# PEER query projection: tokens stationary, 512 weight columns moving, queries transposed afterwards

## The chip, the cores and the metric

One core of a Trainium2 chip runs the whole program. The metric is the device time of one execution in microseconds, the median over runs.

## The reference, cut to what matters

The model has two layers over 128 context and 512 latent tokens, all in fp32. Each layer ends in PEER: queries for 8 heads with two halves of 128, scores against 128 sub-keys per half, two rounds of top 16, and 16 experts per head and token, of which each has a row of 1024 in `peer_u` and in `peer_v`.

```python
q = (xb @ p['peer_w_q']).reshape(TOKEN_BLOCK, PEER_HEADS, 2, PEER_HALF)
s = jnp.einsum('thpd,pnd->thpn', q, p['peer_sub_keys'], preferred_element_type=jnp.float32)
sv, si = lax.top_k(s, PEER_TOPK)
cand = (sv[:, :, 0, :, None] + sv[:, :, 1, None, :]).reshape(TOKEN_BLOCK, PEER_HEADS, PEER_TOPK * PEER_TOPK)
...
act = jax.nn.gelu(jnp.einsum('thkd,td->thk', p['peer_u'][eid], xb, preferred_element_type=jnp.float32))
return jnp.einsum('thk,thkd->td', (gate * act).astype(xb.dtype), p['peer_v'][eid])
```

## The kernel before

The tokens are cut into five blocks of 128: block 0 is the context, 1 to 4 are latent. For each layer every block goes through an input step and an attend-and-route step (`step_attend_route`), and its experts are worked off in the step of a later block, beside that block's own work. A step ends in a barrier of all engines. Of the ten attend-and-route steps the very first has no experts beside it; six carry eight heads of experts (blocks 2, 3 and 4 of both layers), two carry four (block 1), and one carries five (block 0 of the second layer).

One head of experts is 16 `u` rows and 16 `v` rows per token. GpSimd gathers each by an indirect DMA (512 KB) into one of 16 slots (8 in `ring`, 8 in the upper part of `W`), in a fixed order, as soon as the row 16 places before it is used. VectorE multiplies and sums the `u` rows (L601) and every second `v` row (L611). The other `v` rows are added on TensorE (L569), by a matmul with a diagonal matrix that ScalarE makes of the token's weight (L543); four diagonals are kept. VectorE makes the weights of a head (L594) when ScalarE has applied the gelu (L536).

The order on each engine is written out by hand. `rows(share)` works off expert rows up to `share` 256ths of the step's rows, and all engines call it with the same list of shares: `TAIL` up to the end of the attention part, `ROUTE[0..4]` for the route phase, and `before(i)`, which lies halfway to `ROUTE[i]`. Nothing is reordered, so an engine that waits in `rows` holds what stands behind it.

In the route phase x2, transposed, lies in `hT` (128 features by 8 x 128 tokens). The query weights come in four pieces of 512 columns (`w_q`, 2 MB each, two buffers in `W`; SP loads piece c when `q_done` reaches c - 1). For each piece TensorE makes the queries already transposed: for each of four groups of 128 columns, eight matmuls over the features, with the weights stationary and the 128 tokens moving (L1217), into bank 2 or 3. After two of the four groups come the sub-key scores of the piece before (L1207) and the rows up to `before(i)`; behind the piece come the rows up to `ROUTE[i]`. ScalarE makes the diagonals of `before(i)`, then copies the queries from PSUM to `qsel` (L1280), then makes those of `ROUTE[i]`; it also copies the scores to `scores` (L1273). VectorE waits for these (`sc_sb`, L1424) and routes the piece: the searches for the top 16 (`top16`, first instruction L1402), the sums of pairs, and so on, with expert rows in between.

Of the kernel before, what the change touches and what calls it, by code (L numbers as in the profile page):

```python
# [15 lines left out]
P = 128  # L16
DEPTH, D = 2, 1024
KD = D // P
# [15 lines left out]
PH, PK, TOPK = 8, 128, 16  # L34
# [93 lines left out]
def build(nc, a):  # L128
    es = ExitStack()
    with es:  # L130
# [5 lines left out]
        def sem(name):  # L136
            s = es.enter_context(nc.semaphore(name))
            sems.append(s)
            return s
# [17 lines left out]
        ident = sb("ident", [P, P])  # L157
# [3 lines left out]
        hT = sb("hT", [P, KD, P])  # L161
# [88 lines left out]
        scores = toep[:, :, :].rearrange("p h (g n) -> p (h g) n", n=PK)  # L250
        scores2 = xa[:, 0:4 * PK].rearrange("p (g n) -> p g n", n=PK)
        onehot = xa[:, 4 * PK:8 * PK].rearrange("p (s j) -> p s j", j=TOPK)
        cand = big[:, 1792:2304].rearrange("p (h n) -> p h n", h=2)
        cand2 = big[:, 2304:2816].rearrange("p (h n) -> p h n", h=2)
        qsel = bc[:, 0:2, :].rearrange("p a (g t) -> p (a g) t", t=P)
# [14 lines left out]
        def bank(i, n=512, parts=P):  # L270
            return ps[0:parts, i * 512:i * 512 + n]
# [63 lines left out]
        x2T_sb = sem("x2T_sb")  # L335
        q_done = sem("q_done")
        q_sb = sem("q_sb")
        sc_done = sem("sc_done")
        sc_sb = sem("sc_sb")
        cent_done = sem("cent_done")  # L340
# [712 lines left out]
        def step_attend_route(L, b, context, weights, E):  # L1053
# [14 lines left out]
            def before(i):  # L1068

                return ((ROUTE[i - 1] if i else TAIL[-1]) + ROUTE[i]) // 2  # L1070
# [31 lines left out]
            with nc.Block() as block:  # L1102
# [40 lines left out]
                def _(pe):  # L1143
# [51 lines left out]
                    rows(TAIL[3])  # L1195
                    pe.wait_ge(x2T_sb, 1)

                    def sub_key_scores(i):

                        if i == 0:  # L1200
                            pe.wait_ge(piece_in[Q_PIECES], 16)
                        pe.wait_ge(q_sb, i + 1)
                        if i >= 2:

                            pe.wait_ge(sc_sb, i - 1)
                        for g in range(4):
                            last = pe.matmul(bank(i % 2)[:, g * P:(g + 1) * P], qsel[:, 4 * i + g, :], skT[:, g % 2, :], start=True, stop=True)  # L1207
                        last.then_inc(sc_done, 1)

                    for i in range(Q_PIECES):  # L1210
                        pe.wait_ge(piece_in[i], 16)
                        if i >= 2:

                            pe.wait_ge(q_sb, i - 1)
                        for g in range(4):
                            for k in range(KD):
                                last = pe.matmul(bank(2 + i % 2)[:, g * P:(g + 1) * P], w_q[i][:, k, g * P:(g + 1) * P], hT[:, k, :],  # L1217
                                                 start=(k == 0), stop=(k == KD - 1))
                            if g == 1:
                                if i >= 1:  # L1220
                                    sub_key_scores(i - 1)
                                rows(before(i))
                        last.then_inc(q_done, 1)
                        rows(ROUTE[i])
                    sub_key_scores(Q_PIECES - 1)
                    rows(ROUTE[4])
# [3 lines left out]
                def _(act):  # L1230
# [39 lines left out]
                    act.copy(x2e[:, :], ob[:, :])  # L1270
                    def scores_to_sb(i):
                        act.wait_ge(sc_done, i + 1)
                        act.copy(scores[:, 4 * i:4 * i + 4, :], bank(i % 2).rearrange("p (g n) -> p g n", n=PK)).then_inc(sc_sb, 1)  # L1273

                    for i in range(Q_PIECES):
                        if i >= 1:
                            scores_to_sb(i - 1)
                        rows(before(i))
                        act.wait_ge(q_done, i + 1)
                        act.copy(qsel[:, 4 * i:4 * i + 4, :], bank(2 + i % 2).rearrange("p (g t) -> p g t", t=P)).then_inc(q_sb, 1)  # L1280
                        rows(ROUTE[i])
                    scores_to_sb(Q_PIECES - 1)
                    rows(ROUTE[4])
# [351 lines left out]
```

## Time and profile before

| | us |
|---|---|
| median of three runs | 4991.21 (4990.64 to 4997.98) |
| profiled execution | 5015.05 |
| its span | 5013.1 |
| VectorE busy | 3491.5 (70%) |
| TensorE busy | 2958.2 (59%) |
| GpSimd busy | 2870.0 (57%) |
| ScalarE busy | 630.6 (13%) |

The span runs from the first to the last instruction of one profiled execution. The shares of busy time are means over steps with different limits; which engine sets the time of a stage is read from that stage, by the waits and by the table of busy time by stretch. PE is TensorE's matmuls, PEld its weight loads, DVE is VectorE, ACT is ScalarE, POOL is GpSimd, SP is SyncE. An fp32 matmul appears as two records, a transpose as one. The end of a matmul record is modelled and includes its drain, so that the distance between starts is what a stream costs. PEclk is the granted TensorE clock: 1.00 is 2.4 GHz, 0.50 is 1.2 GHz.

### The profile page before, as it was taken

The page shows a single profiled execution, that of the slowest core. Times are in us where ns is not written, and L with a number is a line of the kernel's source. Part 1 is how long each engine was busy: PE and PEld are TensorE (multiplying, and loading weights), DVE is VectorE, ACT ScalarE, POOL GpSimd, SP SyncE. Part 2 cuts the span into 40 slices and gives each one's busy share as a digit, 9 for nine tenths or more (in the row PEclk, how much of TensorE's full clock was granted, in tenths as well). Part 3 has the DMA queues.
Part 4 walks back from the last instruction along what each step waited for, and adds up shares of the span by engine and source line. Part 5 has one row for each costly group of instructions (what it writes and reads, how often), then busy time and mean ns, then how long its engine had stood idle before and what let it go on. Part 6 is the DMA issues. An engine that isn't in the chain of part 4 may idle for free. (4 is left out here: it accounts for less than half of the span.)

```text
span 5013.1 us, 34961 instructions
## 1 busy us (share of the span) xinstructions
PE 2958.2 (59%) x9560; PEld 1554.6 (31%) x9560; DVE 3491.5 (70%) x7207; ACT 630.6 (13%) x1581; POOL 2870.0 (57%) x2857
## 2 busy tenths in 40 slices
PE   7648765465365555657564677645644653654454
PEld 1433343233133222412332334333322331332111
DVE  1265567787787967863578555687797787878775
ACT  0100120120120111100110012112101201211000
POOL 1226655476577557654664565536665765765775
PEclk8778877688688778878777886777787876877677
DMA  8457698799899899989897878869998998998998
GB/s 333 168 206 257 237 344 332 295 387 393 310 408 383 316 381 389 367 338 366 336 374 259 309 249 322 301 219 411 388 349 351 392 380 318 409 389 292 390 403 329
DMA packets 431201, 1676.99 MB, mean 335 GB/s; under 512 B 52160, under 2 KB 60416, under 8 KB 418928
## 3 DMA queue, kind: packets, MB, share of 16 engines
q0 software_dynamic: 370528, 1353.39, 71.0%
q1 hardware_dynamic: 60480, 321.37, 16.3%
q8 instruction: 78, 1.28, 0.1%
q14 instruction: 115, 0.94, 0.1%
HBM read 1653.47 MB, written 27.39 MB: 335 GB/s over the span
## 5 line engine op out<-in xcount | busy, mean ns | idle before, releaser
L569 PE MATMUL ps<-ring,diag 128*128 128x512 f32 x1456 | 852.0, 729 | 753.0 <-ACT diag L543 651.2
L499 POOL DMA_INDIRECT ring<-in_peer_v,eid_s x728 | 753.0, 1034 | 577.3 <-PE ps L569 318.0
L499 POOL DMA_INDIRECT ring<-in_peer_u,eid_s x728 | 800.5, 1100 | 331.8 <-issue 165.3
L601 DVE CUSTOM_DVE_ANT_0 ring<-ring,ps 128x1024 f32<-128x1024 f32 x552 | 665.4, 1217 | 273.7 <-DMA ring<-in_peer_u,eid_s 269.4
L569 PE MATMUL ps<-W,diag 128*128 128x512 f32 x1104 | 604.9, 684 | 301.6 <-DMA W<-in_peer_v,eid_s 199.7
L601 DVE CUSTOM_DVE_ANT_0 W<-W,ps 128x1024 f32<-128x1024 f32 x552 | 661.8, 1216 | 99.3 <-DMA W<-in_peer_u,eid_s 95.5
L499 POOL DMA_INDIRECT W<-in_peer_v,eid_s x552 | 555.2, 1006 | 255.9 <-issue 131.8
L499 POOL DMA_INDIRECT W<-in_peer_u,eid_s x552 | 578.3, 1048 | 214.9 <-issue 126.4
L569 PEld LDWEIGHTS ps<-ring,diag 128*128 128x128 f32 x1456 | 316.1, 231 | 1175.4 <-issue 1009.9
L611 DVE SCALAR_TENSOR_TENSOR acc<-ring,wsel,acc 128x1024 f32<-128x1024 f32 x364 | 474.6, 1304 | 86.2 <-DMA ring<-in_peer_v,eid_s 53.7
L569 PEld LDWEIGHTS ps<-W,diag 128*128 128x128 f32 x1104 | 218.0, 212 | 593.0 <-issue 319.3
L611 DVE SCALAR_TENSOR_TENSOR acc<-W,wsel,acc 128x1024 f32<-128x1024 f32 x276 | 355.1, 1287 | 53.9 <-DMA W<-in_peer_v,eid_s 30.8
L867 PE MATMUL ps<-W,hT 128*128 128x512 f32 (+1 forms) x800 | 321.9, 564 | 33.2 <-DVE hT L997 22.0
L1217 PEld LDWEIGHTS ps<-hT,W 128*128 128x128 f32 x2560 | 304.4, 195 | 41.6 <-issue 39.9
L1217 PE MATMUL ps<-hT,W 128*128 128x128 f32 x2560 | 303.7, 278 | 1.2 <-ACT hT L1266 1.2
L543 ACT ACTIVATE diag<-ident,wsel 128x128 f32<-128x128 f32 x640 | 228.6, 399 | 469.5 <-PE ps L569 315.4
L601 DVE CUSTOM_DVE_ANT_0 ring<-ring,x2e 128x1024 f32<-128x1024 f32 x176 | 219.1, 1282 | 83.1 <-DMA ring<-in_peer_u,eid_s 82.3
L867 PEld LDWEIGHTS ps<-W,hT 128*128 128x128 f32 x800 | 150.3, 201 | 193.5 <-issue 168.2
L748 PE MATMUL ps<-W,condS 128*2 128x512 f32 x384 | 171.4, 606 | 28.7 <-DMA toep<-in_b_ada 28.7
L1168 PE MATMUL ps<-ident,big 128*128 128x128 f32 x504 | 101.6, 339 | 143.4 <-ACT big L1249 143.4
L536 ACT ACTIVATE gel<-dots 128x16 f32<-128x16 f32 x80 | 17.2, 215 | 1298.6 <-DVE dots L601 1298.4
L1153 PE MATMUL ps<-ktB,xs 64*128 64x512 f32 x64 | 49.1, 1123 | 199.6 <-DVE aux L1353 150.0
(223 smaller groups left out, 3267.6 us busy)
## 6 DMA issues: line engine op xcount, KB each, us to landing
W<-in_w_q SPq DMA_DIRECT2D x40, 2048.0 KB
W<-in_w_ada SPq DMA_DIRECT2D x24, 2048.0 KB
W<-in_w_out SPq DMA_DIRECT2D x10, 4096.0 KB, 29.9
W<-in_w_in SPq DMA_DIRECT2D x16, 2048.0 KB, 11.5
ring<-in_peer_u,eid_s POOLq DMA_INDIRECT x728, 9.1
ring<-in_peer_v,eid_s POOLq DMA_INDIRECT x728, 7.1
toep<-mod_rows SPq DMA_DIRECT2D x20, 512.0 KB, 8.9
aux<-mod_rows SPq DMA_DIRECT2D x19, 512.0 KB, 13.8
```

The lines of the kernel that those rows point to most:

```text
L499: pool.indirect_dma_start(slot(E, r), None, a["peer_u"] if kind == "u" else a["peer_v"], bass.IndirectOffsetOnAxis(ap=eid_s[:, h % 4, k:k ...
L536: act.activation(gel[:, h % 2, :], dots[:, h % 2, :], ACT.Gelu_apprx_tanh).then_inc(gelu_sel, 1)
L543: act.activation(diag[:, n % DIAGS, :], ident[:, :], ACT.Copy, scale=wsel[:, h % 2, k:k + 1]).then_inc(diag_done, 1)
L569: last = pe.matmul(acc_ps[:, c * 512:(c + 1) * 512], diag[:, (E.by_pe[r] - 1) % DIAGS, :], slot(E, r)[:, c * 512:(c + 1) * 512], start=Fal ...
L601: dve.tensor_tensor_reduce(out=slot(E, r), in0=slot(E, r), in1=x2, scale=1.0, scalar=0.0, op0=ALU.mult, op1=ALU.add, accum_out=dots[:, h % ...
L611: dve.scalar_tensor_tensor(acc[:, :], slot(E, r), wsel[:, h % 2, k:k + 1], acc[:, :], ALU.mult, ALU.add).then_inc(used_dve, 1)
L748: last = pe.matmul(bank(c % NB, parts=2), condS[:, k, :], ada[:, c % NB, k, :], start=(k == 0), stop=(k == KD - 1))
L867: last = pe.matmul(bank(c, n), hT[:, k, :], w_in[c][:, k, :], start=(k == 0), stop=(k == KD - 1))
L1153: pe.matmul(near(i, lat), q, k[:, k0 * P:k0 * P + lat], start=True, stop=True)
L1168: last = pe.transpose(into, pr[:, i % 2, s * P:(s + 1) * P], ident[:, :])
L1217: last = pe.matmul(bank(2 + i % 2)[:, g * P:(g + 1) * P], w_q[i][:, k, g * P:(g + 1) * P], hT[:, k, :], start=(k == 0), stop=(k == KD - 1))
```

## The change

The operands of the query matmuls change places. `hT` is stationary and all 512 columns of the piece move, eight matmuls per piece in place of 32; the result has the tokens on the partitions. ScalarE copies it to `q_rows`, a part of `big`; four transposes bring it to bank 0, and ScalarE copies that to `qsel`. The scores use bank 1 alone, so each waits for the copy of the one before. A piece is done in two halves of four features each, with the sub-key scores of the piece before and the rows up to `before(i)` between them, except for piece 0: there the rows up to `before(0)` come after both halves on TensorE, and after the copy of the queries on ScalarE. The transposes of a piece stand right behind it on TensorE (for piece 0 behind these rows), ahead of the rows up to `ROUTE[i]`. Two semaphores are added.

```diff
+        q_rows = big[:, 2816:3840].rearrange("p (a n) -> p a n", a=2)
...
+        qT_done = sem("qT_done")
+        qT_sb = sem("qT_sb")
...
+                    def queries(i, half):
+
+                        for k in range(half * KD // 2, (half + 1) * KD // 2):
+                            last = pe.matmul(bank(2 + i % 2), hT[:, k, :], w_q[i][:, k, :], start=(k == 0), stop=(k == KD - 1))
+                        if half:
+                            last.then_inc(q_done, 1)
+
+                    def queries_transposed(i):
+                        pe.wait_ge(q_sb, i + 1)
+                        if i >= 1:
+
+                            pe.wait_ge(qT_sb, i)
+                        for g in range(4):
+                            last = pe.transpose(bank(0)[:, g * P:(g + 1) * P], q_rows[:, i % 2, g * P:(g + 1) * P], ident[:, :])
+                        last.then_inc(qT_done, 1)
+
                     def sub_key_scores(i):
 
                         if i == 0:
                             pe.wait_ge(piece_in[Q_PIECES], 16)
-                        pe.wait_ge(q_sb, i + 1)
-                        if i >= 2:
-
-                            pe.wait_ge(sc_sb, i - 1)
+                        pe.wait_ge(qT_sb, i + 1)
+                        if i >= 1:
+
+                            pe.wait_ge(sc_sb, i)
                         for g in range(4):
-                            last = pe.matmul(bank(i % 2)[:, g * P:(g + 1) * P], qsel[:, 4 * i + g, :], skT[:, g % 2, :], start=True, stop=True)
+                            last = pe.matmul(bank(1)[:, g * P:(g + 1) * P], qsel[:, 4 * i + g, :], skT[:, g % 2, :], start=True, stop=True)
                         last.then_inc(sc_done, 1)
 
                     for i in range(Q_PIECES):
...
-                        for g in range(4):
-                            for k in range(KD):
-                                last = pe.matmul(bank(2 + i % 2)[:, g * P:(g + 1) * P], w_q[i][:, k, g * P:(g + 1) * P], hT[:, k, :],
-                                                 start=(k == 0), stop=(k == KD - 1))
-                            if g == 1:
-                                if i >= 1:
-                                    sub_key_scores(i - 1)
-                                rows(before(i))
-                        last.then_inc(q_done, 1)
+                        queries(i, 0)
+                        if i >= 1:
+                            sub_key_scores(i - 1)
+                            rows(before(i))
+                        queries(i, 1)
+                        if i == 0:
+                            rows(before(i))
+                        queries_transposed(i)
                         rows(ROUTE[i])
...
                     for i in range(Q_PIECES):
                         if i >= 1:
                             scores_to_sb(i - 1)
-                        rows(before(i))
+                            rows(before(i))
                         act.wait_ge(q_done, i + 1)
-                        act.copy(qsel[:, 4 * i:4 * i + 4, :], bank(2 + i % 2).rearrange("p (g t) -> p g t", t=P)).then_inc(q_sb, 1)
+                        if i >= 2:
+
+                            act.wait_ge(qT_done, i - 1)
+                        act.copy(q_rows[:, i % 2, :], bank(2 + i % 2)).then_inc(q_sb, 1)
+                        if i == 0:
+                            rows(before(i))
+                        act.wait_ge(qT_done, i + 1)
+                        act.copy(qsel[:, 4 * i:4 * i + 4, :], bank(0).rearrange("p (g t) -> p g t", t=P)).then_inc(qT_sb, 1)
                         rows(ROUTE[i])
```

## Rows read from the trace of the kernel before

**Rows 1.** Page, costliest groups: busy us, mean ns, idle before and its releaser.
```profile
L1217 PEld LDWEIGHTS ps<-hT,W 128*128 128x128 f32 x2560 | 304.4, 195 | 41.6 <-issue 39.9
L1217 PE MATMUL ps<-hT,W 128*128 128x128 f32 x2560 | 303.7, 278 | 1.2 <-ACT hT L1266 1.2
```

**Rows 2.** View of line L1402: what ended VectorE's idle time, us, times.
```profile
  ACT toep L1273: 146.2, 21
```

**Rows 3.** Timeline of VectorE: start us, us, line, tiles, [idle before <- releaser].
```profile
255.56 0.87 DVE L1402 MAX8 big<-toep 128x8 f32<-128x128 f32 x4 [17.78 <-ACT toep L1273]
...
3278.53 0.88 DVE L1402 MAX8 big<-toep 128x8 f32<-128x128 f32 x4 [1.81 <-ACT toep L1273]
...
4481.66 0.87 DVE L1402 MAX8 big<-toep 128x8 f32<-128x128 f32 x4 [9.39 <-ACT toep L1273]
...
4515.40 0.87 DVE L1402 MAX8 big<-toep 128x8 f32<-128x128 f32 x4 [3.02 <-ACT toep L1273]
```

**Rows 4.** VectorE's waits, 4460 to 4631: us in total, times, longest us.
```profile
DVE ring L601 <- DMA ring<-in_peer_u,eid_s: 1.3, 1, 1.3
```

**Rows 5.** Busy time by stretch: us, PE, PEld, DVE, ACT, POOL, PEclk, DMA share, GB/s.
```profile
4470.00:4480.00 10.00, 8.93 (x58) 6.86 (x57) 2.17 (x3) 1.18 (x3) 7.56 (x9) 1.00 1.05 427
4520.00:4530.00 10.00, 8.93 (x58) 6.86 (x57) 9.82 (x31) 1.17 (x3) 6.18 (x7) 1.00 1.02 402
...
4550.00:4560.00 10.00, 0.00 (x0) 0.00 (x0) 9.76 (x36) 0.69 (x2) 7.35 (x7) 0.50 0.85 307
```

**Rows 6.** Timeline of TensorE, end of the last step with eight heads.
```profile
4614.34 8.82 PE L569 MATMUL ps<-ring,diag 128*128 128x512 f32 x16 [19.10 <-ACT diag L543]
```

**Rows 7.** Timeline of TensorE, last step, up to the first score.
```profile
4461.06 3.73 PE L1217 MATMUL ps<-hT,W 128*128 128x128 f32 x32
4464.63 1.88 PE L569 MATMUL ps<-ring,diag 128*128 128x512 f32 x4
...
4468.07 3.73 PE L1217 MATMUL ps<-hT,W 128*128 128x128 f32 x32
4472.87 1.96 PE L569 MATMUL ps<-W,diag 128*128 128x512 f32 x4 [1.07 <-ACT diag L543]
...
4476.38 3.73 PE L1217 MATMUL ps<-hT,W 128*128 128x128 f32 x32
4479.95 1.06 PE L1207 MATMUL ps<-aux 128*128 128x128 f32 x8
```

**Rows 8.** Timeline of ScalarE, the same stretch.
```profile
4460.06 0.69 ACT L543 ACTIVATE diag<-ident,wsel 128x128 f32<-128x128 f32 x2
4471.84 0.59 ACT L1280 COPY aux<-ps 128x512 f32<-128x512 f32 x1 [11.08 <-PE ps L1217]
```

**Rows 9.** Timeline of TensorE, the output projection and the expert rows behind it.
```profile
3191.43 7.03 PE L1185 MATMUL ps<-W,hT 128*128 128x512 f32 x16
3198.30 3.60 PE L569 MATMUL ps<-ring,diag 128*128 128x512 f32 x8
```

**Rows 10.** Timeline of TensorE, four transposes in an input step.
```profile
393.42 0.61 PE L903 MATMUL ps<-ident,big 128*128 128x128 f32 x4
```

**Rows 11.** Timeline of TensorE, step without experts, last sub-key scores.
```profile
275.43 1.16 PE L1207 MATMUL ps<-aux 128*128 128x128 f32 x8 [0.68 <-ACT aux L1280]
```

**Rows 12.** Timeline of TensorE, expert rows before second scores, four and eight heads.
```profile
3260.31 3.75 PE L569 MATMUL ps<-ring,diag 128*128 128x512 f32 x4 [10.16 <-ACT diag L543]
...
4504.68 5.60 PE L569 MATMUL ps<-ring,diag 128*128 128x512 f32 x8 [11.60 <-ACT diag L543]
```

**Rows 13.** Timeline of ScalarE and VectorE, last step, fourth score.
```profile
4571.27 0.59 ACT L1273 COPY toep<-ps 128x512 f32<-128x512 f32 x1 [7.50 <-PE ps L1207]
...
4578.04 0.86 DVE L1402 MAX8 big<-toep 128x8 f32<-128x128 f32 x4
```

**Rows 14.** Timeline of GpSimd, last step, ahead of the first score.
```profile
4461.50 0.94 POOL L499 DMA_INDIRECT ring<-in_peer_v,eid_s  x1 [5.85 <-PE ps L569]
```

**Rows 15.** Busy time by stretch (columns as rows 5), attention with four heads.
```profile
692.00:696.00 4.00, 2.76 (x13) 1.52 (x12) 3.45 (x9) 2.16 (x6) 1.86 (x3) 1.00 1.03 410
```

More of the change, by code:

```diff
@@ L1272, in scores_to_sb @@
                         act.wait_ge(sc_done, i + 1)
-                        act.copy(scores[:, 4 * i:4 * i + 4, :], bank(i % 2).rearrange("p (g n) -> p g n", n=PK)).then_inc(sc_sb, 1)
+                        act.copy(scores[:, 4 * i:4 * i + 4, :], bank(1).rearrange("p (g n) -> p g n", n=PK)).then_inc(sc_sb, 1)
                     for i in range(Q_PIECES):
```

## The prediction

> **What bounds the kernel now.** I read the page's list of groups first. The query projection (L1217) is 2560 matmul records, two per fp32 matmul, with as many weight loads; both lanes show the same busy time, about 304 us, or 119 ns per pair, and almost no idle time before them, none of it put down to a DMA [rows 1]. That is a busy figure, so it doesn't say whether anybody waits for these matmuls. The view of who waits for whom does. The only reader of the scores is VectorE's first search (L1402), and it stood idle 146.2 us in 21 waits for the score copy L1273 [rows 2]. Ten of them are the first score of the ten attend-and-route steps, 17.78 us in the step without experts, 9.39 us in the last one [rows 3]. Of the other eleven six are the second score of the eight-head steps (3.02 us in the last one), two the second (1.81 us) and two the fourth of the four-head steps, one the third of the five-head step [rows 3].
>
> Is that idle time on the path? In the last route phase (4460 to 4631) VectorE waits 9.39 + 3.02 us for scores, 1.3 us once for a gathered row, ahead of the first score, and for nothing else that counts [rows 3, 4]. The table by stretch says the same: before the first score VectorE is busy 2.17 of 10 us, and after it 9.8 of 10, while the DMA share, full up to 4530, then falls below one [rows 5]. So from the first score to the barrier VectorE's instruction stream sets the end: a microsecond more before a score is a microsecond more in the step. TensorE's last expert rows, which end at the barrier, hang on VectorE too, through the diagonal that they wait 19.10 us for [rows 6]. All nine route phases with experts have this shape, so the change is priced by the moment at which a score reaches VectorE, not by TensorE's busy time.
>
> **The chain to the first score, last step.** TensorE: half of piece 0 at 4461.06, the expert rows of `before(0)` at 4464.63 without any wait, the other half at 4468.07; then it idles 1.07 us, since ScalarE copies the queries (4471.84, 0.59 us) ahead of the next diagonals; expert rows at 4472.87, half of piece 1 at 4476.38, sub-key scores at 4479.95 [rows 7, 8]. The diagonals of `before(0)` had been made at 4460.06 [rows 8].
>
> **The change part by part.**
>
> *Fewer, wider matmuls.* A half piece now is 32 records of 128 columns, 4476.38 to 4479.95, 3.57 us [rows 7]. Afterwards it is 8 records of 512. The nearest row is the output projection L1185, which has the very form of the new one (hT stationary, W moving, 512 columns): 16 records from 3191.43 to the next row at 3198.30, 6.87 us, so 3.44 us for 8 [rows 9]. The gain is 0.135 us a half. Columns are what costs; the loads lie beside the matmuls already.
>
> Here a rule of the Trainium skill speaks for more (TensorE: Matmul & The Clock Gate, Back-to-back issue gap): in a stream of loads and matmuls it gives about 81 ns for 128 columns and 131 ns for 512, so that four narrow ones cost far more than a wide one. The trace does not bear this out: 3.57 us over 32 is 112 ns and 6.87 us over 16 is 429 ns, nearly four to one. An estimate by that page's ratio would make a half piece 1.4 us.
>
> *`before(0)` moved behind both halves, on TensorE and ScalarE.* ScalarE now waits for the whole of piece 0 and copies it before it makes the diagonals of `before(0)`, so TensorE has nothing to do between. That is the present pattern "copy, then diagonal", 1.07 us [rows 7], and it now stands before these rows too, where today there is no wait: +1.07.
>
> *Four transposes a piece.* A group of four full-clock transposes takes 0.61 us to its end [rows 10]. For piece 0 the copy that they read is long done. Behind them on ScalarE stands the copy of the transposed queries (the old copy's shape, 0.59) and then the diagonals of `ROUTE[0]`: again 1.07, which takes the place of the old 1.07. +0.61. For later pieces the transposes follow the piece directly; TensorE stands in `queries_transposed` until ScalarE has copied. The nearest row is the last sub-key scores of the step without experts, 0.68 us behind exactly such a copy [rows 11]. So each later piece holds TensorE 0.68 + 0.61 = 1.29 us more, and the expert rows and the next half piece queue behind that.
>
> *First score, a step with experts:* 3 halves save 0.41, +1.07, +0.61: **+1.27 us**.
>
> *Second or third score, eight and five heads.* The wait of 3.02 us starts with VectorE itself: it makes the weights of the next head, TensorE idles 11.60 us for their diagonal, then does eight records, a half piece and the sub-key scores [rows 12]. The 1.29 us of piece 1 fall into these 11.60 us and cost nothing; if that cover were gone they would cost 1.29. Only the half is shorter: **-0.14**. The third score of the five-head step hangs on a diagonal in the same way.
>
> *Second score, four heads.* Here the expert rows that wait for VectorE (10.16 us) lie in `before(1)`, ahead of the second half of piece 1 [rows 12], so its transposes are behind the wait and on the chain: 1.29 less two halves, **+1.02**. The fourth score hangs on a diagonal behind its transposes: zero. Of the scores that are not waited for, the last step's fourth has the least lead: copied by 4571.86, searched from 4578.04, 6.2 us [rows 13].
>
> *Step without experts.* Only the first score is waited for: the drain at the end of piece 0, so far overlapped (16 records show 7.03 us and the next starts after 6.87, 0.16 [rows 9]), 0.68, four transposes at 0.11 as the 128-column records, less three halves: **+0.9**.
>
> *Other edits.* `q_done` of piece 0 comes some 3.4 us earlier, as does SP's load of piece 2: no query matmul waits for a DMA [rows 1], zero. One bank for scores instead of two: each score copy has a whole piece of time to end, zero. The copies and transposes of pieces 2 and 3 hold TensorE 1.29 us too, inside the leads named above.
>
> **The sum.** Six steps of eight heads (1.27 - 0.14) 6.8, the five-head step 1.1, two of four heads (1.27 + 1.02) 4.6, the one without experts 0.9: **+13.4 us**. Against the profiled execution (span 5013.1, time 5015.05) that makes 5028; that run is 0.5% above the median, and all terms are local differences, so I add them to the median of the three runs: 4991.2 + 13.4 = **5004.6 us**.
>
> **Unknown costs.** The wait before `before(0)` could be from 0 (if its diagonal needn't wait) to 1.7 (copy and transposes both first); I take the row's 1.07, being the same sequence on the same engines: nine steps, -9.6 to +5.7. The 0.68 behind a copy could be as much as 1.07; it counts in three places, +1.2.
>
> **The rivals.**
>
> *A. Gathers run dry.* The expert rows of `before(0)` are done 4.4 us later, and so are the slots that they free: GpSimd already waits 5.85 us for such a row at 4461.50 [rows 14]. It would have to catch up its gathers; VectorE asks for a late one soon after the first score. For it: the DMA engines are full there [rows 5]. Against it: VectorE stands 9 us before that score while slots fill, and waits for no gather afterwards [rows 4]. Up to 3 us a step: 9 times 1 to 2.5, so 5014 to 5027. I say 0.14.
>
> *B. The clock falls.* 0.68, transposes and 1.07 leave TensorE without wide matmuls for over 2 us a piece. Eight records took 5.60 us after the idle 11.60 [rows 12] against 3.51 at full clock [rows 7], so a fall costs what follows up to twice its time: 3.5 + 3.4 + 0.9 in the first chain, 7.8 us in each of ten steps, 78 on top of 5004.6: some 5083. Against: an attention stretch in which TensorE was busy 2.76 of 4 us, with transposes and small matmuls, kept the granted clock at 1.00 [rows 15], and the 1.07 us of rows 7 did not cost it either. 0.05.
>
> *C. It doesn't count (not slower).* In the eight-head steps the DMA engines are full up to 4530, 50 us past the first score [rows 5]. If the gathers set the pace there, a VectorE that starts 1.1 us later finds more rows landed and catches up, and only the other four steps pay: 6.6 us, 4998. It decides if VectorE waits for gathers between the first score and 4530; today it does not [rows 4], so 0.14.
>
> *D. Faster.* If the 128-column stream were paced by weight loads (their lane is as busy as the matmuls', [rows 1]), the wide form could save most of a half piece. Were a half down at 1.44 us, the first score would come 4.7 us earlier and the second 2.1 us: with nine and six such steps 4991.2 - 42 - 13, some 4935. Rows 9 speak against it. 0.05.
>
> **How the numbers follow.** The forecast has 0.62, A 0.14, C 0.14, B 0.05, D 0.05. Its own range is 4999 to 5009. The range takes in C below and most of A above: 4996 to 5020; left out are B, D and A's upper end. A measurement of this kernel can tell about 0.2%, 10 us, from no change, so the border lies at 5001.2, and I put 0.15 of the forecast's weight under it: slower 0.62 x 0.85 + 0.14 + 0.05 = 0.72, same 0.62 x 0.15 + 0.14 = 0.23, faster 0.05.
>
> **What would show it.** In the profile of the changed kernel: 512-column records of the projection at 0.43 us; TensorE idle about 1.07 us in front of the first expert rows after piece 0; the first search of an eight-head step waiting some 10.7 us instead of 9.39, the second about 2.9, and the second search of a four-head step 2.8 instead of 1.81; VectorE busy 9.7 of 10 afterwards. Wrong would be: VectorE waits for gathers in the route phase (A), a granted clock under 1.00 between the first transposes and the first score (B), longer first waits with unchanged step times (C), or a half piece well under 3.4 us (D).

## The result and the profile after

The changed kernel takes 5026.11 us (median of four runs, 5020.65 to 5031.28) against 4990.93 (four runs of the kernel before beside them): ratio 1.0051, 95% interval 1.0029 to 1.0072. The ratios in this text are those on record with their intervals, not quotients of the two medians, which would be 1.0070 here, some +35 us. A second measurement with more runs, the first experiment below, gives 1.0036, interval 1.0019 to 1.0052. The change makes the kernel slower by some 18 to 25 us. The forecast was 5004.6, +13.4; the range, 4996 to 5020, holds the time that either ratio gives (5016.7 and 5009.2 on 4991.2), while the plain median of the first four runs lies above it.

The projection on the page, the costliest groups; the columns are those of [rows 1]. Below it the view of VectorE's first search, as [rows 2].

```profile
L1204 PE MATMUL ps<-W,hT 128*128 128x512 f32 x640 | 292.3, 603 | 1.2 <-ACT hT L1284 1.2
...
  ACT toep L1291: 164.1, 21
```

The projection's busy time fell from 303.7 to 292.3 us, and a quarter of the records is left. VectorE's wait for scores rose from 146.2 to 164.1 us in the same 21 waits. Most of the gain was where nobody waited for it; the loss is where the page's list of groups doesn't show it.

The last route phase again, TensorE from piece 0 to the second score, to be laid beside [rows 7, 12]:

```profile
4464.39 7.03 PE L1204 MATMUL ps<-W,hT 128*128 128x512 f32 x16
4472.49 1.96 PE L572 MATMUL ps<-ring,diag 128*128 128x512 f32 x4 [1.07 <-ACT diag L546]
4474.28 1.88 PE L572 MATMUL ps<-W,diag 128*128 128x512 f32 x4
4475.99 0.60 PE L1214 MATMUL ps<-ident,big 128*128 128x128 f32 x4
4477.66 1.96 PE L572 MATMUL ps<-W,diag 128*128 128x512 f32 x4 [1.07 <-ACT diag L546]
...
4481.17 3.60 PE L1204 MATMUL ps<-W,hT 128*128 128x512 f32 x8
4484.60 1.05 PE L1226 MATMUL ps<-aux 128*128 128x128 f32 x8
...
4494.50 0.66 PE L1214 MATMUL ps<-ident,big 128*128 128x128 f32 x4 [0.68 <-ACT big L1301]
...
4509.32 6.38 PE L572 MATMUL ps<-ring,diag 128*128 128x512 f32 x8 [11.14 <-ACT diag L546]
```

Half a piece is 4481.17 to 4484.60, 3.43 us, against 3.57 before. Ahead of the first score there are now two waits of 1.07 us for a diagonal where [rows 7] has one, with the transposes between them. From the start of piece 0 to the scores it is 20.21 us against 18.89.

What VectorE waits for, same phase (us in total, times, longest), and its searches:

```profile
DVE big L1427 <- ACT toep L1291: 13.8, 2, 10.2
DVE ring L604 <- DMA ring<-in_peer_u,eid_s: 1.3, 1, 1.3
```

```profile
255.36 0.87 DVE L1427 MAX8 big<-toep 128x8 f32<-128x128 f32 x4 [19.36 <-ACT toep L1291]
...
3276.30 0.87 DVE L1427 MAX8 big<-toep 128x8 f32<-128x128 f32 x4 [2.22 <-ACT toep L1291]
...
4486.31 0.87 DVE L1427 MAX8 big<-toep 128x8 f32<-128x128 f32 x4 [10.19 <-ACT toep L1291]
...
4520.68 0.88 DVE L1427 MAX8 big<-toep 128x8 f32<-128x128 f32 x4 [3.57 <-ACT toep L1291]
```

No wait for a gather took the place of the waits for scores: the one of 1.3 us stands ahead of the first score, as in [rows 4]. The first search starts 21.92 us after piece 0 begins, in the kernel before 20.60.

Summed over the ten route phases, from the copy of x2 to the softmax over the gates, the profile after is 16.6 us longer than the profile before, and that of the first experiment, the same kernel again, 17.4 us. The later steps, which the change doesn't touch, scatter by some 10 us from profile to profile: the last step, which has only experts, took 360.5 us in the one profile of the changed kernel and 349.0 in the other. So the sums over the route phases are the finer measure of the two, and the +18 us of the second measurement agrees with them.

### The profile page after: what moved, and what is told of

The parts are those of the page before. It is cut to its first block and busy times, and to the rows that moved or that the text cites. A ratio compares the mean times of both kernels' runs of the same rounds, so it can differ in the third digit from the quotient of the medians.

```text
span 5029.5 us, 31541 instructions
## 1 busy us (share of the span) xinstructions
PE 2982.4 (59%) x7800; PEld 1398.3 (28%) x7800; DVE 3491.5 (69%) x7207; ACT 654.1 (13%) x1621; POOL 2876.3 (57%) x2857
## 5 line engine op out<-in xcount | busy, mean ns | idle before, releaser
L572 PE MATMUL ps<-ring,diag 128*128 128x512 f32 x1456 | 862.9, 737 | 634.8 <-ACT diag L546 530.9
L1204 PE MATMUL ps<-W,hT 128*128 128x512 f32 x640 | 292.3, 603 | 1.2 <-ACT hT L1284 1.2
L870 PEld LDWEIGHTS ps<-W,hT 128*128 128x128 f32 x800 | 152.4, 204 | 200.0 <-issue 174.7
L1204 PEld LDWEIGHTS ps<-W,hT 128*128 128x128 f32 x640 | 124.7, 196 | 159.9 <-issue 158.3
```

The source lines that it names most:

```text
L572: last = pe.matmul(acc_ps[:, c * 512:(c + 1) * 512], diag[:, (E.by_pe[r] - 1) % DIAGS, :], slot(E, r)[:, c * 512:(c + 1) * 512], start=Fal ...
L870: last = pe.matmul(bank(c, n), hT[:, k, :], w_in[c][:, k, :], start=(k == 0), stop=(k == KD - 1))
L1204: last = pe.matmul(bank(2 + i % 2), hT[:, k, :], w_q[i][:, k, :], start=(k == 0), stop=(k == KD - 1))
```

## The experiments

**Once more.** The changed kernel, no edit.

> The changed kernel once more, for a second profile and more times. Theory of the route phases: from the copy of hT to the softmax of the gates the ten route phases are together 13 to 17 us longer than before (16.6 in the first pair of profiles, 13.4 by the sum), and the steps that the diff does not touch differ by chance, so that the time is 13 to 20 us over the kernel before. Theory of a cost elsewhere: the steps without an edit run longer too, above all the last one, which holds only experts (360.5 us between its two VectorE sums in the first profile after, 350.5 before), and the time is 25 to 35 us over.

5022.98 us (12 runs) beside 4999.97 of the kernel before: ratio 1.0036, interval 1.0019 to 1.0052, some +18 us (9.5 to 26). First scores in the eight-head steps come 1.32 us later in most, their second waits add up to 21.40 us against 18.36 before (20.86 in the first profile after). Two profiles of the changed kernel agree on where the time is.

**The old order in the changed kernel.** The rows up to `before(0)` go back between the halves of piece 0, their diagonals ahead of the copy.

```diff
                         queries(i, 0)
                         if i >= 1:
                             sub_key_scores(i - 1)
-                            rows(before(i))
+                        rows(before(i))
                         queries(i, 1)
-                        if i == 0:
-                            rows(before(i))
                         queries_transposed(i)
...
```

> The changed kernel with the rows of before(0) back between the two halves of piece 0 on TensorE, and their diagonals back ahead of the copy on ScalarE. By the prediction's term (moving these rows costs 1.07 us) the first score comes 1.07 us earlier than in the changed kernel, 9.6 us in nine steps. Rival: the cost is the second copy, not the place of the rows. Then TensorE waits 0.68 us for the copy of the queries in front of the transposes instead of 1.07 in front of the rows, the first score comes only 0.4 us earlier, 3.5 us in nine steps.

5025.48 us, ratio 1.0042, interval 1.0024 to 1.0061: no difference from the changed kernel that could be measured. In the profile the first score comes 0.91 to 0.94 us later than in the kernel before in five of the steps with experts, 0.4 us earlier than in the changed kernel, and not the 1.07 by which the prediction priced the move. Its route phases are 12.8 us longer than before, some 4 us less than those of the changed kernel, where the price of the move asked for 9.6. Two eight-head steps come 2.6 us later than before instead; in both TensorE's clock fell. TensorE in the first of these steps, and the table by stretch over the same records (columns as [rows 5]):

```profile
2027.73 3.60 PE L1204 MATMUL ps<-W,hT 128*128 128x512 f32 x8
2032.01 0.66 PE L1214 MATMUL ps<-ident,big 128*128 128x128 f32 x4 [0.68 <-ACT big L1299]
2033.73 3.30 PE L572 MATMUL ps<-W,diag 128*128 128x512 f32 x4 [1.07 <-ACT diag L546]
2036.82 2.28 PE L572 MATMUL ps<-ring,diag 128*128 128x512 f32 x4
```

```profile
2031.00:2033.50 2.50, 0.99 (x5) 0.42 (x4) 1.09 (x1) 1.39 (x4) 1.89 (x3) 1.00 1.02 406
2033.50:2036.00 2.50, 2.27 (x4) 1.00 (x5) 0.00 (x0) 0.37 (x2) 1.89 (x3) 0.64 1.12 447
2036.00:2039.00 3.00, 3.00 (x7) 1.28 (x6) 0.00 (x0) 0.00 (x0) 2.02 (x3) 0.73 1.00 422
```

Without the expert rows between copy and transposes, 0.68, the transposes and 1.07 follow one another, the stretch that rival B feared. The eight expert records behind it took 5.20 us instead of 3.51, in two of the nine steps with experts. The changed kernel's order, with expert rows between, shows 1.00 throughout that stretch.

**The move alone.** The kernel before, its narrow matmuls kept, with the rows up to `before(0)` behind both halves, and their diagonals on ScalarE behind the copy of the queries.

```diff
-                            if g == 1:
-                                if i >= 1:
-                                    sub_key_scores(i - 1)
+                            if g == 1 and i >= 1:
+                                sub_key_scores(i - 1)
                                 rows(before(i))
                         last.then_inc(q_done, 1)
+                        if i == 0:
+                            rows(before(i))
...
```

> The kernel before with only the rows of before(0) moved behind all of piece 0 on TensorE and behind the copy on ScalarE; narrow matmuls, no transposes. By the prediction's term: +1.07 us to each first score, +9.6 us in all. Rival (the second copy is what costs): the wait of 1.07 us moves from the rows of ROUTE[0] to those of before(0), the diagonals of ROUTE[0] are ready, first scores and time as before within 2 us.

5004.97 us, ratio 0.9998, interval 0.9981 to 1.0015. In the eight- and four-head steps the first score moves by -0.06 to +0.13 us. The trace says why; TensorE in the last route phase:

```profile
4464.93 1.96 PE L569 MATMUL ps<-ring,diag 128*128 128x512 f32 x4 [1.07 <-ACT diag L543]
4466.72 3.60 PE L569 MATMUL ps<-W,diag 128*128 128x512 f32 x8
4470.15 1.88 PE L569 MATMUL ps<-ring,diag 128*128 128x512 f32 x4
4471.87 3.73 PE L1217 MATMUL ps<-hT,W 128*128 128x128 f32 x32
4475.44 1.06 PE L1207 MATMUL ps<-aux 128*128 128x128 f32 x8
```

There is one wait of 1.07 us, as before: the rows of `before(0)` take it along with them, and those of `ROUTE[0]` follow without one. The move costs nothing. Only the five-head step lost 2.73 us, 2.45 of them a wait of TensorE for a gathered row ahead of its half of piece 1, which it doesn't have there in the kernel before.

**The wide form alone.** Hidden state stationary, 512 columns moving, and neither transposes nor a second copy; the sub-key scores are taken over the untransposed queries, so that other experts are chosen and the output isn't the reference's.

```diff
-                        for g in range(4):
-                            for k in range(KD):
-                                last = pe.matmul(bank(2 + i % 2)[:, g * P:(g + 1) * P], w_q[i][:, k, g * P:(g + 1) * P], hT[:, k, :],
-                                                 start=(k == 0), stop=(k == KD - 1))
-                            if g == 1:
+                        for k in range(KD):
+                            last = pe.matmul(bank(2 + i % 2), hT[:, k, :], w_q[i][:, k, :], start=(k == 0), stop=(k == KD - 1))
+                            if k == KD // 2 - 1:
```

> The kernel before with only the wide form: hT stationary, 512 columns move, order of the rows as before, no transposes and no second copy. The queries are copied to qsel as they are, so the scores are taken over tokens in place of features and the experts chosen are others; the number of instructions behind it and the bytes gathered stay. By the sum: 0.135 us a half, first scores 0.4 us earlier, second ones 0.14 to 0.27, 5 to 6 us faster in all. By the rule of narrow against wide matmuls (a half piece in 1.4 us): first scores 6.4 us earlier, over 50 us faster.

4996.25 us, ratio 0.9986, interval 0.9969 to 1.0003. The first score comes 0.41 or 0.42 us earlier in five of the steps, three halves at 0.135 us each. The route phases are 7.4 us shorter, where the sum had 5 to 6. That is all that the wide form brings; rival D is out.

**More time ahead of the first score, nothing else.** The kernel before, the first half of piece 0 computed twice.

```diff
-                        for g in range(4):
+                        for g in ([0, 1] if i == 0 else []) + list(range(4)):
```

> The kernel before, with the first two of the four column groups of piece 0 computed twice: 32 more records, 3.57 us more ahead of every first score, and the later pieces as they were. Theory of the prediction (a microsecond before the first score is one in the step): first waits 9.4 to 13.0 us, ten times 3.57, some +36 us (ratio 1.007). Rival C (does not count in the steps where the DMA engines are full past the first score): only the two four-head steps, the five-head step and the one without experts pay, some +14 us (1.003). Were the transfers or TensorE the limit throughout: 0.

5035.63 us, ratio 1.0069, interval 1.0052 to 1.0086, +34.5 us (26 to 43). The first scores come 3.57 to 3.60 us later in nine steps and 3.21 in one, 35.4 in all, and the rest of the phases gives back 1.5. A microsecond ahead of the first score is one in the step, in the steps with full DMA engines too. Rival C is out, for a score that comes later.

**Less time ahead of the first score.** The kernel before, with the sub-key scores of piece 0 right behind that piece; on ScalarE their copy goes ahead of the rows up to `before(0)` in the same way.

```diff
-                            if g == 1:
-                                if i >= 1:
+                            if g == 1 and i >= 1:
+                                if i >= 2:
                                     sub_key_scores(i - 1)
                                 rows(before(i))
                         last.then_inc(q_done, 1)
+                        if i == 0:
+                            sub_key_scores(0)
+                            rows(before(i))
                         rows(ROUTE[i])
...
```

> The kernel before, with the sub-key scores of piece 0 taken right behind piece 0 on TensorE, and its score copy ahead of the rows up to before(0) on ScalarE. The first score then no longer stands behind eight expert records, half of piece 1 and their 1.07 us wait: 1.9 + 1.9 + 1.07 + 3.57 us less and 1.3 us for the handoffs through two copies more, so about 7 us earlier in a step with eight heads. Theory of the prediction (from the first score on VectorE's stream alone sets the end, a microsecond before a score is one in the step): first wait 9.4 to about 2 us in steps with experts, about 5 us earlier in the step without, nine times 7 plus 5, some -65 us (ratio 0.987); part of it may come back as later waits for the second score, which hangs on VectorE's own weights. Rival C (the gathers set the pace up to 50 us past the first score): VectorE waits for gathered rows in the route phase instead, only four steps gain, some -25 us (0.995), or nothing if the transfers fill the whole step.

4972.33 us (8 runs), ratio 0.9947, interval 0.9926 to 0.9967. The first scores come 84.7 us earlier in all, 9.1 in the last step, but the phases end only 37 us earlier. VectorE's waits in the last route phase (columns as [rows 4]):

```profile
DVE ring L601 <- DMA ring<-in_peer_u,eid_s: 7.9, 3, 4.2
DVE big L1409 <- ACT toep L1276: 3.8, 1, 3.8
```

The 9.39 us of [rows 3] are gone, and 7.9 us of waits for gathered rows, 1.3 of which were there before, stand in their place. Summed over the ten route phases VectorE's waits for scores fall from 146.2 to 63.1 us, and its waits for gathered rows rise from 13.7 to 58.6. So rival C's mechanism exists, on the other side of today's balance: the long wait for the first score is also the time in which the gathers come ahead. The six eight-head steps, whose first scores come 54 us earlier, end only 10.7 us earlier, while the two four-head steps, without such waits, give 20.8 of the 37. That is rival C's picture, and the -26 us (-37 to -16) meet its forecast of some -25.

**The same on the changed kernel.** On ScalarE, too, the copy of that score goes ahead of the rows up to `before(0)`, as above.

```diff
...
                         queries(i, 1)
+                        queries_transposed(i)
                         if i == 0:
+                            sub_key_scores(0)
                             rows(before(i))
-                        queries_transposed(i)
...
```

> The same edit on the changed kernel: scores of piece 0 right behind its transposes, score copy 0 ahead of the rows up to before(0). The chain to the first score loses eight expert records, half a piece and one of the two 1.07 us waits. Theory of the prediction: against the kernel before about -50 us (some 7 us earlier than in the changed kernel in nine steps, +18 for the change itself), and 10 to 15 us slower than the same edit on the kernel before, since the handoff through a second copy and the transposes (0.68 + 0.61 us) stays in every step. Rival C: as for the edit on the kernel before, about -7 us against the kernel before.

4982.19 us (12 runs), ratio 0.9977, interval 0.9963 to 0.9991: faster than the kernel before, and behind the same edit on the kernel before by 0.3%, some 10 to 15 us, as the theory had it; the two intervals just overlap, and the route phases are 8.7 us apart. Its size, -11 us and not -50, is close to rival C's -7 and falls short for the reason of the last experiment: route phases 28 us shorter, first scores 76 us earlier, and 66.8 us of waits for gathered rows.

**The clock before the second score.** The changed kernel with 40 matmuls of the identity in the idle time of [rows 12], in the six steps with eight heads.

```diff
                     if on_pe(kind, k):
+                        if filler is not None and k == 0:
+                            filler()
...
+                    def filler():
+                        for n in range(40):
+                            pe.matmul(bank(2)[:, 0:P], ident[:, :], ident[:, :], start=True, stop=True)
...
-                        rows(ROUTE[i])
+                        rows(ROUTE[i], filler if i == 1 and E is not None and E.heads == PH else None)
```

> The changed kernel, with 40 matmuls of the identity by itself, 80 records of 128 columns, some 8.9 us, put into TensorE's idle time of 11.1 us ahead of the expert rows before the second score, in the six steps with eight heads; their result is read by nobody. Theory under test (the second score comes later in the changed kernel because the granted clock is still at 0.50 when these eight records start, and returns a microsecond later than before): the clock stays at 1.00, the eight records take 3.5 instead of 6.2 to 6.6 us, the second wait falls from 3.6 to some 0.8 us, six steps by about 2.8 us, -17 us against the changed kernel, so about level with the kernel before (1.000). Rival (the records are slow for another reason, the gathered rows or the diagonals arriving one by one): they still take some 6 us and the time stays at +18 us (1.0036). Third: the added matmuls hold up VectorE's or ScalarE's hand-over: slower than the changed kernel.

5006.98 us (12 runs), ratio 1.0015, interval 1.0002 to 1.0029. TensorE in the last of these steps:

```profile
4488.75 9.09 PE L1221 MATMUL ps<-ident 128*128 128x128 f32 x80
4500.06 3.67 PE L574 MATMUL ps<-ring,diag 128*128 128x512 f32 x8 [2.21 <-ACT diag L546]
4503.56 3.60 PE L1206 MATMUL ps<-W,hT 128*128 128x512 f32 x8
```

The eight records take 3.50 us (4500.06 to 4503.56) instead of 6.22, at a granted clock of 1.00, and five of the six second waits are 0.85 or 0.86 us, the sixth 1.13. They start at the same point as without the filling, 23.0 us after the first search (23.3 in one step): TensorE waits for VectorE's weights either way. The route phases are 16.3 us shorter than in the profile after; by the ratios, 1.0015 against 1.0036, the time fell by some 10 us.

**The same on the kernel before**, with 40 and with 50 idle matmuls; the edit is that of the last experiment, in the loop over the pieces of the kernel before.

> The kernel before with the same 40 idle matmuls in TensorE's idle time before the second score of the six steps with eight heads. It asks how much of what the filled changed kernel won is owed to the change, and how much the kernel before loses in the same place. Theory (the eight expert records there take 5.3 to 5.8 us instead of 3.5 because the granted clock is still at 0.50 when they start, in the kernel before too): second waits 3.0 to some 0.9 us, six steps by about 2.1 us, -12 us (ratio 0.9975), and the distance to the filled changed kernel stays some 12 to 15 us, the change's price without its clock term. Rival (only the changed kernel meets the lower clock there, the kernel before is held by something else): 0, ratio 1.000.

> As the kernel before with 40 idle matmuls, but with 50: there 3.41 us of idle time were left behind them, against 2.21 us in the changed kernel, and the eight expert rows still took 5.2 us. With ten more, some 2.2 us, about 1.2 us of idle time is left. Theory (it is the granted clock, which had fallen again in those 3.41 us): the eight records take 3.5 us, the second waits fall from 3.0 to some 0.9 us in six steps, -12 us against the kernel before (ratio 0.9975). Rival (in the kernel before something else holds these rows, a gather or the diagonals): they stay at 5.2 us and the ratio at 1.000.

With 40: 4997.2 us, ratio 0.9998, interval 0.9982 to 1.0015, second waits of 2.63 to 2.78 us. The weights come after a longer idle time there, and 2.4 to 3.4 us of it were left, with rows of 5.05 to 5.21 us in all six steps. TensorE in the last step, and the table by stretch:

```profile
4505.28 9.09 PE L1202 MATMUL ps<-ident 128*128 128x128 f32 x80
4517.78 5.37 PE L571 MATMUL ps<-ring,diag 128*128 128x512 f32 x8 [3.41 <-ACT diag L543]
```

```profile
4516.00:4518.00 2.00, 0.22 (x1) 0.25 (x2) 1.97 (x4) 0.69 (x2) 0.93 (x2) 1.00 1.03 412
4518.00:4520.00 2.00, 2.00 (x4) 0.73 (x4) 1.93 (x7) 0.00 (x0) 0.26 (x1) 0.59 1.02 406
4520.00:4522.00 2.00, 2.00 (x4) 0.85 (x3) 1.90 (x4) 0.00 (x0) 0.76 (x1) 0.56 1.03 412
```

The granted clock fell behind that gap, as the expert rows began. The length of the gap is not the whole of it: one step has these 5.21 us behind a gap of 2.42, and one of the filled changed kernel 3.50 us behind a gap of 2.50. With 50: 4991.73 us, ratio 0.9988, interval 0.9973 to 1.0002; the rows take 3.44 to 3.51 us, the second waits are 1.08 to 1.19, and the route phases are 13.3 us shorter than in the profile before. The time alone, -6 us (-13 to +1), would not tell this from no change. The rows before the second score are slow in both kernels because of the clock. With that out of the way in both, the changed kernel's route phases are 13.6 us longer (+0.3 against -13.3), and the ratios, 1.0015 and 0.9988, are some 13 us apart. From the first to the second search of an eight-head step it is then 31.80 us before and 31.67 now, -0.13.

**Early score and filled idle time together**, on the kernel before, with 20 idle matmuls.

> The kernel before with the early sub-key scores of piece 0 and 20 idle matmuls, some 4.4 us, in TensorE's remaining idle time of 6.4 us ahead of the expert rows before the second score. Both theories agreed on the parts; what is open is whether they add. If the second wait that the early score leaves (3.9 us in the last step) is what sets the end there: its rows at full clock save some 1.8 us in six steps, -10 us more than the early score alone (0.9947 to about 0.993). If the gathered rows set the pace by then (VectorE waits up to 8 us for them there): nothing more, 0.995.

4978.91 us (8 runs), ratio 0.9948, interval 0.9929 to 0.9967: nothing beyond the early score alone. TensorE, last step:

```profile
4462.04 4.63 PE L1202 MATMUL ps<-ident 128*128 128x128 f32 x40
4469.37 3.15 PE L571 MATMUL ps<-ring,diag 128*128 128x512 f32 x4 [2.70 <-DMA ring<-in_peer_v,eid_s]
4474.48 3.78 PE L571 MATMUL ps<-ring,diag 128*128 128x512 f32 x4 [1.97 <-DMA ring<-in_peer_v,eid_s]
```

Both expert rows now wait for their gathers. In this profile VectorE's waits for gathered rows are 74.2 us, against 58.6 with the early score alone, and the route phases are only 17.9 us shorter than in the profile before, against 37. The early score by itself is as fast as any version tried, 26 us ahead of the kernel before.

## Why the prediction was right, and where not

- **The bound** (a microsecond before a score is one in the step): right for a later score. The half piece done twice puts 35.4 us ahead of the first scores and 34.5 (26 to 43) on the time. For an earlier score it does not hold: 84.7 us earlier gave 26.
- **The half piece, -0.135 us**: right, 3.57 to 3.43. The Trainium skill's figures for a stream (TensorE: Matmul & The Clock Gate, Back-to-back issue gap), about 81 ns for 128 columns and 131 ns for 512, do not fit these matmuls: the trace shows 112 ns a record before and 429 after, for four times the columns.
- **The transposes, 0.61, and 0.68 behind a copy**: right, 0.60 for piece 0, and 0.68 ahead of the transposes of piece 1.
- **"`before(0)` moved ... +1.07"**: the wait came, the step that put it to the move failed. The move alone costs 0 (-0.06 to +0.13), since the old wait goes with it. The new one belongs to the second copy, which the prediction let take the place of the old: the queries now pass through ScalarE twice, and each pass makes TensorE wait. With the old order back, the sum by copies is 0.68 + 0.61 + 1.07, less the old 1.07 and three halves, 0.41: 0.88; measured 0.91 to 0.94. The prediction's price of the move would have left 0.2.
- **First score, steps with experts, +1.27**: 1.26 to 1.34 in six of the nine steps, 0.95 and 1.58 in two. In those two the granted clock still stood at 0.50 as piece 0 began, for 0.8 us in the kernel before and for 0.5 us in the changed one. The five-head step missed, +2.20: there TensorE waited 0.61 us for a gathered row ahead of the half piece (1.10 us in the repeat). That is gathers running late, as in rival A, in one step and at a fraction of its price.
- **Step without experts, +0.9**: 1.58 and 1.65 in two profiles of the changed kernel, 1.02 in a third, with the filled idle time. In both kernels piece 0 begins there at a granted clock of 0.50: for 4.4 us in the profile before, for 5.5 and 5.7 us in the first two of the changed kernel and 4.4 us in the third. Each microsecond at half speed costs half of one, so that 0.6 of the 1.58 is the clock's, and what is left is 1.0. Other kernels with the old piece 0 scatter as much: their first score came 0.01 to 0.54 us later than in the profile before. The sum had left the clock out.
- **Second score, eight heads, -0.14**: wrong. The cover held: the expert rows start 23.0 us after the first search in both kernels, so piece 1's copy and transposes cost nothing, and with the clock levelled in both kernels the step's term comes out, -0.13. But the rows behind the idle time are slower: 6.16 to 6.42 us in five steps (5.04 in one) against 5.31 to 5.78, as the clock was given back later after they began. The step priced the half piece behind the idle time and took the eight rows ahead of it as unchanged. The waits add up to 20.86 us, 21.40 in the repeat, against 18.36: +2.5 to +3.0 instead of -0.8.
- **Second score, four heads, +1.02**: +0.44 and +0.41. The copy and the transposes are on the chain, as said; but the half piece behind the rows of [rows 12] starts at a granted clock of 0.50 in both kernels, and 1.00 comes back about 2 us after its start before and about 1 us after it now, so that it shows 4.04 us instead of 4.82. The term of that half, taken at full clock although the four records ahead of it in [rows 12] show 3.75 us, was mis-sized: -0.78, not -0.135. The fourth score, priced at zero, moved by -0.85 and +0.35.
- **The sum, +13.4**: 16.6 and 17.4 in the route phases. With the clock levelled before the second score of the eight-head steps in both kernels it is 13.6. That this is so near 13.4 is partly luck. The eight-head steps then give 7.0 us where the sum had 6.8, but the five-head step gives 3.2 instead of 1.1, the four-head steps 2.9 instead of 4.6 and the step without experts 0.5 instead of 0.9, and these misses cancel.

**The rivals.** A showed in one step only. C fell for a later score, and holds for an earlier one. D fell with the wide form alone. B, a clock lost between the transposes and the first score, does not happen in the changed kernel, but did in two steps of the old order, once the expert rows between copy and transposes were gone. What the prediction had not seen is a small form of it, in a place where the clock is down anyway: when it comes back. Here are both kernels behind the idle time, first the kernel before, then the changed one:

```profile
4506.00:4508.00 2.00, 2.00 (x3) 0.68 (x3) 1.90 (x4) 0.00 (x0) 0.00 (x0) 0.50 1.03 410
4508.00:4509.00 1.00, 1.00 (x3) 0.50 (x2) 0.97 (x2) 0.00 (x0) 0.29 (x1) 0.71 1.03 410
4509.00:4511.00 2.00, 2.00 (x11) 1.28 (x11) 1.93 (x3) 0.00 (x0) 1.70 (x2) 1.00 1.02 406
```

```profile
4513.00:4514.50 1.50, 1.50 (x3) 0.54 (x2) 1.43 (x3) 0.00 (x0) 1.15 (x1) 0.50 1.02 407
4514.50:4516.00 1.50, 1.50 (x5) 0.71 (x4) 1.46 (x3) 0.00 (x0) 1.19 (x2) 0.91 1.03 410
4516.00:4518.00 2.00, 2.00 (x6) 0.92 (x5) 1.11 (x2) 0.00 (x0) 1.70 (x2) 1.00 1.03 410
```

The expert rows began at 4504.68 and at 4509.32; the granted clock is 1.00 again some 4 us after that in the first and over 5 us after it in the second. The Trainium skill (TensorE: Matmul & The Clock Gate, What's actually happening) calls the low clock the default, from which activity releases the array; the filled idle time agrees, 1.00 and 3.50 us against 0.50 at the start of the rows and 6.22 us. The later return comes with the transposes and the second copy, for without them the same eight records took 5.12 to 5.80 us with the move alone, 5.35 to 5.94 with the wide form alone and 5.09 to 5.47 behind the half piece done twice. How they bring it about stays open.

## What to carry to other kernels

Price a change where the engine that sets the end waits, not by the busy time of the engine it relieves: 11.4 us less of projection on TensorE came with some 18 us more of time. Count the passes through another engine on the way to that wait, since each costs a hand-over (0.68 and 1.07 us here) whatever is done in between, and before putting a wait to a move, look whether the move takes along one that is already there. A path that costs one for one when lengthened need not pay one for one when shortened: of 85 us taken away before the first scores, 45 came back as waits for gathers.

## What the runs showed of the hardware that was not expected

After some 11 us without matmuls the same eight fp32 records took anything from 5.0 to 6.6 us in two profiles of the changed kernel, by when the granted clock came back (3.0 to 6.1 us after they began), and 3.5 us where idle matmuls had filled that time. Behind such matmuls gaps of 2.2 to 2.5 us kept the clock at 1.00 in the changed kernel, and gaps of 2.4 to 3.4 us lost it in the kernel before, where the fall showed, in five steps of six, only once the next matmuls had begun (5.05 to 5.21 us for the eight records). Ahead of the first score 0.68, four transposes and 1.07 us in a row lost it in two steps of nine, 5.20 us for eight records instead of 3.51. And the return of the clock can decide the sign of a small term: in the eight-head steps the eight records cost the changed kernel 0.6 to 0.7 us each in the mean (6.08 and 6.16 us against 5.49), in the four-head steps the half piece gave 0.6 back.
